# Gated delta recurrence of a hybrid decoder trunk: from 128x128 tiles and pairs of chunks to 32x32 tiles and four chunks in a pipeline

**Profiler page.** How to read it: one execution, slowest core, us unless ns; L and a number is a source line. 1 busy time by engine, 2 the same in 40 slices (tenths; PEclk the granted TensorE clock), 3 DMA queues, 4 the chain that set the end, 5 groups by cost and what they waited for, 6 DMA issues and landing times. The chain is left out here.

```text
span 3022.1 us, 45985 instructions
## 1 busy us (share of the span) xinstructions
PE 2854.6 (94%) x18498; PEld 2741.4 (91%) x18498; DVE 1542.6 (51%) x2304; ACT 962.2 (32%) x1691; POOL 583.8 (19%) x321
## 2 busy tenths in 40 slices
PE   6999988979999999999989999996899999999997
PEld 5999978859999999999979888884899999999996
DVE  4057434346753444443482577774676434444436
ACT  3325534425411111111152456663451111111113
POOL 1212134400122222222200121210003222222210
PEclk8999989979999999999999999997999999999999
DMA  4111100033321111111141221214332111111103
GB/s 146 51 43 36 30 10 0 1 91 107 108 71 55 42 42 42 42 42 51 32 134 31 66 90 59 90 56 152 119 108 70 43 55 42 42 42 42 42 14 114
DMA packets 183492, 184.96 MB, mean 61 GB/s; under 512 B 10469, under 2 KB 168549, under 8 KB 183296
## 3 DMA queue, kind: packets, MB, share of 16 engines
q1 hardware_dynamic: 183380, 183.45, 19.3%
HBM read 151.13 MB, written 32.57 MB: 61 GB/s over the span
## 5 line engine op out<-in xcount | busy, mean ns | idle before, releaser
L1560 DVE TENSOR_TENSOR acc<-acc,ps 128x1032 f32<-128x1032 f32 x144 | 177.0, 1229 | 231.9 <-PE ps L124 231.9
L1964 PE MATMUL ps<-mix_in0hi,in0wh 128*128 128x344 f32 x600 | 197.1, 329 | 13.1 <-POOL mix_in0lo L247 7.9
L124 PE MATMUL ps<-midlo,rest0wh 128*128 128x344 f32 x984 | 209.1, 321 | 0.0
L124 PE MATMUL ps<-mix_out1lo,rest1wh 128*128 128x344 f32 x984 | 209.0, 321 | 0.0
L124 PE MATMUL ps<-midhi,rest0wl 128*128 128x344 f32 x984 | 208.6, 320 | 0.0
L124 PE MATMUL ps<-mix_out1hi,rest1wh 128*128 128x344 f32 x984 | 208.6, 320 | 0.0
L124 PE MATMUL ps<-midhi,rest0wh 128*128 128x344 f32 x984 | 208.5, 320 | 0.0
L124 PE MATMUL ps<-mix_out1hi,rest1wl 128*128 128x344 f32 x984 | 208.5, 320 | 0.0
L1964 PE MATMUL ps<-mix_in0lo,in0wh 128*128 128x344 f32 x600 | 192.5, 321 | 0.0
L1964 PE MATMUL ps<-mix_in0hi,in0wl 128*128 128x344 f32 x600 | 192.4, 321 | 0.0
L124 PEld LDWEIGHTS ps<-midhi,rest0wl 128*128 128x128 f32 x984 | 165.6, 188 | 0.0
(11 more groups left out here) (508 smaller groups left out, 6917.4 us busy)
## 6 DMA issues: line engine op xcount, KB each, us to landing
wraw<-in_w_ffn_gate SPq DMA_DIRECT2D x22, 1024.0 KB, 5.3
wraw<-in_w_ffn_up SPq DMA_DIRECT2D x22, 1024.0 KB, 5.3
wraw<-in_w_ffn_down SPq DMA_DIRECT2D x22, 1024.0 KB
wraw<-x_scratch SPq DMA_DIRECT2D x96, 172.0 KB, 3.0
x_scratch<-acc SPq DMA_DIRECT2D x72, 172.0 KB, 2.9
wraw<-in_w_in_even SPq DMA_DIRECT2D x24, 512.0 KB, 3.8
wraw<-in_w_in_odd SPq DMA_DIRECT2D x24, 512.0 KB, 4.6
sr_page<-in_cache_k SPq DMA_DIRECT2D x16, 512.0 KB, 4.1
```

The costliest lines, as they stand in the source:

```text
L124: ins = pe.matmul(ps[:, 3 * r + c, 0:CH], w, h[:, c * CH:(c + 1) * CH], start=first and n == 0, stop=last and n == 2)
L1560: dve.tensor_tensor(a, a, region(T.ps, m % 2), ALU.add).then_inc(collected, 1)
L1964: ins = pe.matmul(bank(n, c), w[n % 2][:, k, :], cut(h[:, k, :], c), start=first and m == 0, stop=final and m == 2)
```

**Old kernel.**

| | us |
|---|---|
| median of 3 runs | 3022.91 (3021.74 to 3024.07) |
| the profiled execution | 3023.94 |
| its span in the profile | 3022.1 |
| TensorE busy with matmuls | 2854.6 (94%) |
| weight loads | 2741.4 (91%) |
| VectorE | 1542.6 (51%) |
| ScalarE | 962.2 (32%) |
| GpSimd | 583.8 (19%) |

**Reference program.**

```
A   = where(strict, beta * decay * (k k^T), 0)
rhs = beta * (v - eG * (k S))
U   = triangular_solve(A + I, rhs)          # unit lower triangular
o   = eG * (q S) + ((q k^T) * decay) U
S   = eG[-1] * S + (k * w_end)^T U          # carried to the next chunk
```

**Patch.** The inversion works on 32x32 blocks for block sizes 1 to 16 (`SMALL` = 5 masks, of which the first needs no matmul), on four diagonal tiles of the array at once by `tile_position`, for four heads. T (`tc`) and T transposed (`ttc`) lie in one tile `turns`; `merge` makes both products into one bank (`pair`) and one VectorE subtraction of 256 columns renews both, so `turn_merged` and `move_tt` are gone. VectorE's own 32x32 transpose makes the first `tc`. Two steps with tiles of 32 and 64 (`off_32`, `merge_32`, `off_64`, `merge_64`) join the blocks into the 128x128 `tt`, which is zero below. ScalarE gathers the diagonal blocks (`compact`); GpSimd multiplies them by five masks in one operation (`mask`) and scales keys, values and queries in place; the copies into `tiles` and `rows` are gone. The gates are spread with 32 rows of selector in place of 64.

The pair loop becomes eleven unrolled rounds. In a round four chunks are at work: f = r + 3 in its front part, y = r + 2 in levels 1 to 4, z = r + 1 in the 32 and 64 steps and `keys`, r in `solve`, `outer` and `output`. TensorE's order is in the diff. VectorE's order is differences(f), take_u(r), update(y, 1), scores(f), take_32(z), new_state(r), update(y, 2), key_scores(f), query_scores(f), update(y, 3), take_64(z), update(y, 4), place(y), first(f). ScalarE's is move_p1(y, 1), move_p5(z), decay(f), move_p1(y, 2), move_p6(z), move_p1(y, 3), compact(f), move_p1(y, 4), take_output(r), take_keys(f), move_w2(z), take_values(f).

```diff
-    LV = 7
-    UP = LV - 1
+    B = 32
+    SMALL = 5
+    NB = P // B
...
+        pt = sb("pt", [P, 4, H, P])
+        lc, am = sb("lc", [P, H, B]), sb("am", [P, 2, SMALL, H, B])
+        turns = sb("turns", [P, 3, 2, H, B])
+        tc, ttc = turns[:, :, 0], turns[:, :, 1]
+        p1, p5 = sb("p1", [P, H, B]), sb("p5", [P, H, B])
+        ta, p6 = sb("ta", [P, H, 2 * B]), sb("p6", [P, H, 2 * B])
...
+        small = [T.ps[:, n, 0:H * B].rearrange("p (h n) -> p h n", h=H) for n in range(8)]
+        pair = T.ps[:, 5, 0:2 * H * B].rearrange("p (s h n) -> p s h n", s=2, h=H)
...
+                for j in range(NB):
+                    level = consts[rows(j), C_LEVEL:C_LEVEL + SMALL * P].rearrange("p (l n) -> p l n", l=SMALL)
+                    sp.dma_start(masks[rows(j)], level[:, :, rows(j)]).then_inc(con_in, 16)
+                    sp.dma_start(ident[rows(j)], consts[rows(j), C_ID + B * j:C_ID + B * j + B]).then_inc(con_in, 16)
...
+                def spread_gates(c):
+                    if c:
+                        pe.wait_ge(decayed, 5 * c)
+                        pe.wait_ge(beta_used, c)
+                    if c > 3:
+                        pe.wait_ge(o_moved, c - 3)
+                        pe.wait_ge(s_updated, c - 3)
                     for h in heads:
+                        for half in range(2):
+                            r = slice(32 * half, 32 * half + 32)
+                            pe.matmul(bank[1 - half][:, h, :], sel[r, H * half + h, :], gates[r, cols(c)],
+                                      start=True, stop=True)
+                    if c:
+                        pe.wait_ge(v_taken, c)
+                    pe.transpose(T.ps[:, 2, 0:64], gates[:, cols(c)], T.ident[0:64, 0:64]).then_inc(spread, 1)
...
+                def off_block(c, l):
+                    pe.wait_ge(updated, SMALL * c + l)
+                    pe.wait_ge(masked, c + 1)
                     for h in heads:
+                        for j in range(NB):
+                            ins = pe.matmul(small[4][rows(j), h, :], am[rows(j), c % 2, l, h, :], tc[rows(j), c % 3, h, :],
+                                            start=True, stop=True, tile_position=(B * j, B * j))
+                    ins.then_inc(p1_made, 1)
+                def merge(c, l):
+                    pe.wait_ge(p1_moved, (SMALL - 1) * c + l)
+                    pe.wait_ge(updated, SMALL * c + l)
                     for h in heads:
+                        for j in range(NB):
+                            pe.matmul(pair[rows(j), 0, h, :], ttc[rows(j), c % 3, h, :], p1[rows(j), h, :],
+                                      start=True, stop=True, tile_position=(B * j, B * j))
                     for h in heads:
+                        for j in range(NB):
+                            ins = pe.matmul(pair[rows(j), 1, h, :], p1[rows(j), h, :], ttc[rows(j), c % 3, h, :],
+                                            start=True, stop=True, tile_position=(B * j, B * j))
+                    ins.then_inc(merged, 1)
+                def off_32(c):
+                    pe.wait_ge(updated, SMALL * c + SMALL)
+                    if c:
+                        pe.wait_ge(tt_done, c)
                     for h in heads:
+                        for j in (0, 2):
+                            ins = pe.matmul(small[6][rows(j + 1), h, :], lt[rows(j), c % 3, h, rows(j + 1)],
+                                            tc[rows(j), c % 3, h, :], start=True, stop=True, tile_position=(B * j, B * j + B))
+                    ins.then_inc(p5_made, 1)
+                def merge_32(c):
+                    pe.wait_ge(p5_moved, c + 1)
+                    pe.wait_ge(updated, SMALL * c + SMALL)
                     for h in heads:
+                        for j in (0, 2):
+                            pe.matmul(small[6][rows(j), h, :], p5[rows(j + 1), h, :], ttc[rows(j + 1), c % 3, h, :],
+                                      start=True, stop=True, tile_position=(B * j + B, B * j))
+                        ins = pe.matmul(small[6][rows(1), h, :], ttc[rows(1), c % 3, h, :], p5[rows(1), h, :],
+                                        start=True, stop=True, tile_position=(B, B))
+                    ins.then_inc(r5_made, 1)
+                def off_64(c):
+                    pe.wait_ge(r5_moved, c + 1)
                     for h in heads:
+                        ins = pe.matmul(wide[rows(2, 2), h, :], lt[rows(0, 2), c % 3, h, rows(2, 2)], ta[rows(0, 2), h, :],
+                                        start=True, stop=True, tile_position=(0, 2 * B))
+                    ins.then_inc(p6_made, 1)
+                def merge_64(c):
+                    pe.wait_ge(p6_moved, c + 1)
                     for h in heads:
+                        ins = pe.matmul(wide[rows(0, 2), h, :], p6[rows(2, 2), h, :], tt[rows(2, 2), c % 2, h, rows(2, 2)],
+                                        start=True, stop=True, tile_position=(2 * B, 0))
+                    ins.then_inc(r6_made, 1)
...
+                def outer(c):
+                    pe.wait_ge(u_moved, c + 1)
+                    if c + 3 < NCHUNK:
+                        pe.wait_ge(beta_used, c + 4)
...
+                for r in range(-3, NCHUNK):
+                    z, y, f = r + 1, r + 2, r + 3
+                    has_r, has_z, has_y, has_f = (0 <= c < NCHUNK for c in (r, z, y, f))
+                    if has_f:
+                        spread_gates(f)
+                    if has_y:
+                        off_block(y, 1)
+                    if has_z:
+                        off_32(z)
+                    if has_r:
+                        solve(r)
+                    if has_y:
+                        merge(y, 1)
+                    if has_f:
+                        key_key(f)
+                    if has_z:
+                        merge_32(z)
+                    if has_y:
+                        off_block(y, 2)
+                    if has_r:
+                        outer(r)
+                    if has_y:
+                        merge(y, 2)
+                    if has_z:
+                        off_64(z)
+                    if has_f:
+                        key_query(f)
+                    if has_y:
+                        off_block(y, 3)
+                    if has_r:
+                        output(r, heads[0:2])
+                    if has_y:
+                        merge(y, 3)
+                    if has_z:
+                        merge_64(z)
+                    if has_r:
+                        output(r, heads[2:4])
+                    if has_y:
+                        off_block(y, 4)
+                    if has_f:
+                        turn_keys(f)
+                    if has_y:
+                        merge(y, 4)
+                    if has_z:
+                        keys(z)
+                    if has_f:
+                        turn_values(f)
             @block.vector
             def _(dve):
...
+                def first(c):
+                    dve.wait_ge(masked, c + 1)
+                    dve.tensor_tensor(ttc[:, c % 3], over(ident[:], H), am[:, c % 2, 0], ALU.subtract).then_inc(turned, 1)
+                    dve.wait_ge(turned, c + 1)
+                    dve.transpose(tc[:, c % 3].rearrange("p h n -> p (h n)"), ttc[:, c % 3].rearrange("p h n -> p (h n)")
+                                  ).then_inc(updated, 1)
+                def update(c, l):
+                    dve.wait_ge(merged, (SMALL - 1) * c + l)
+                    dve.wait_ge(updated, SMALL * c + l)
+                    dve.tensor_tensor(turns[:, c % 3], turns[:, c % 3], pair, ALU.subtract).then_inc(updated, 1)
+                def place(c):
+                    x = c % 2
+                    dve.wait_ge(updated, SMALL * c + SMALL)
+                    for j in range(NB):
+                        dve.tensor_copy(tt[rows(j), x, :, rows(j)], ttc[rows(j), c % 3])
+                    for j in range(2):
+                        dve.tensor_copy(ta[rows(j), :, rows(j)], tc[rows(j), c % 3])
+                def take_32(c):
+                    x = c % 2
+                    dve.wait_ge(r5_made, c + 1)
+                    for j in (0, 2):
+                        dve.tensor_scalar(tt[rows(j), x, :, rows(j + 1)], small[6][rows(j)], -1.0, None, ALU.mult)
+                    dve.tensor_scalar(ta[rows(1), :, rows(0)], small[6][rows(1)], -1.0, None, ALU.mult).then_inc(r5_moved, 1)
+                def take_64(c):
+                    dve.wait_ge(r6_made, c + 1)
+                    dve.tensor_scalar(tt[rows(0, 2), c % 2, :, rows(2, 2)], wide[rows(0, 2)], -1.0, None, ALU.mult
+                                      ).then_inc(tt_done, 1)
...
+                def new_state(c):
+                    x = c % 2
+                    dve.wait_ge(s_made, c + 1)
+                    dve.wait_ge(decayed, 5 * (c + 1))
...
+                def compact(c):
+                    act.wait_ge(lt_done, c + 1)
+                    if c:
```

(65 more changed lines are left out.)

388 lines of the change are left out of this document (164 added, 224 removed).

**Outcome.**

| | before | after |
|---|---|---|
| median | 3022.59 us (3021.74 to 3024.07, 4 runs) | 2977.41 us (2969.06 to 2980.10, 4 runs) |
| the profiled execution | 3023.94 | 2980.10 |
| its span | 3022.1 | 2978.3 |

A forecast was written before the change was run, and what follows sets the result against it. TensorE's own work was taken to bound the kernel. The recurrence stage falls from 237.9 to 212.6 us (-25.3), start +0.8, end -1.6: -26 from the median 3022.91 gives 2997 us, range 2968 to 3062.

The forecast's parts named there:

- the one switch: TensorE's tile form changes 20 times a round, at 0.18 us each (ends 0.1 and 0.3): 3.6 us a round.
- The start and end: Stage's edges: first matmul 0.8 us later from more DMAs, next stage 1.6 us sooner because the state is ready before the output.
- the price of the small records: 32x32 matmuls on TensorE, levels 1 to 4: 0.0255 us a record taken from L3454, 9.8 us a chunk; lower end 0.013.
- rival 2: Small records run faster, at 0.013 us, and VectorE's chain at the round's end then shows: 2972 us; chance 0.09.
- The tight place: VectorE's end of a round: update 4, place and first end 3.2 us after merge 4, next off_block due at 3.1.
- The allowance of 5 us for uncovered hand-offs: Added to the rounds' 207.6 us, for one in eight of 32 hand-off pairs of 1.36 us not covered.
- the forecast's rounds: Stage times: round -3 10.0 us, -2 19, -1 20.8, five full ones 122, then 20.4, 9.2 and 6.2.
- the signs that the prediction named: Full round near 24.4 us, off_block 0.8, merge 1.6, switch 0.2, TensorE busy nearly throughout, clock 1.0, last matmul near 600.
- Rival 3: Small tiles in off_block and merge do not run side by side, 0.064 us a record: 3128 us; chance 0.10.
- the turn of the sign: Price of a small record from which the forecast gain of 26 us is gone: 0.033 us.
- Rival 4: TensorE's clock falls to its lower level in the rounds: 3077 us, by halves 3037; chance 0.11.
- Rival 5: Pipeline does not cover its hand-offs, as four engines each keep one fixed order: 36 us more, 3033 us; chance 0.12.

The follow-up runs named there:

- experiment 2: Changed kernel with VectorE doing first before place, and place moved into the next round behind differences: 2944.79 us, ratio 0.9746 to the kernel before.
- experiment 1: Changed kernel with VectorE doing first ahead of place at the round's end, nothing else changed: 2953.95 us, ratio 0.9766 to the kernel before.
- experiment 4: Changed kernel with off_block and merge going through four heads of one tile before the next tile: 3035.65 us, ratio 1.0033 to the kernel before.
- experiment 10: Changed kernel's operations with every engine taking one chunk after the other, no overlap of chunks: 3098.97 us, ratio 1.0255 to the kernel before.
- experiment 6: experiment 2 with VectorE turning the factor itself and merge's second product removed: 2945.98 us, ratio 0.9742 to the kernel before.
- experiment 9: experiment 6 with 128 long-met waits added on ScalarE and 64 on VectorE in the set-up block: 2948.03 us, ratio 0.9741 to the kernel before.
- 5: experiment 2 with 128 long-met waits added to ScalarE's part of the set-up block: 2943.12 us, ratio 0.9730 to the kernel before.

**Why the prediction was right, and where its sizes were off.**

**The sign and the place were right**: 45 us faster by the medians, where 26 were forecast; the gain is in the recurrence stage, it comes from TensorE's work, and the one switch read costs 0.19 us where 0.18 was taken. The start and end were counted at -0.8 us together; from the parts that stand outside the 185.0 they are -2.0 (54.9 less the 52.9 between 237.9 and 185.0).

**The step whose size was wrong is the price of the small records**, "this price decides the case". It was taken as 0.0255 us and is 0.0084. L3454's records have 128 columns, these have 32; the prediction let the count of columns lower its price at most by half (0.013), and even that end was too high. Scaled by columns the same row would have given 0.0064. By 424 records the measured price takes 7.3 us off a full round: 24.4 - 7.3 = 17.1, and round 0 took 17.2, the rounds of experiment 2 16.8. So what happened is rival 2, which had a chance of 0.09, and its second half as well: VectorE's chain at the round's end shows.

**The second term that was mis-sized is `place`.** The tight place was named, at 3.2 us against 3.1, with copies at 0.28. The four into `tt` took 0.65 on average, so that TensorE waited 17 us (18.9 less the 1.9 that stay in experiment 1), and the lower clock after a wait added half as much or more; experiment 2 prices the two together at 23 us from round 0 on, 29 with the ramp of that profile. The row that the 0.28 came from, L2702, is a copy out of PSUM, in a stretch where GpSimd did nothing; these copies lie in SBUF and ran beside GpSimd. The allowance of 5 us for uncovered hand-offs stood for the wrong thing: the hand-offs at the levels are covered (2.4 us in all for p1).

**How the errors add up**, against the forecast's rounds: round -3 2.6 us shorter and round -2 also 2.6, round -1 1.7 longer (clock 0.50), rounds 0 to 3 82.0 against 97.6, rounds 4 to 7 56.7 against 60.2, the allowance 5: together 27.6 us less than 212.6. Then 10.5 us came back in the later stages, for which the sum had no term. Without them the kernel would have been near 2967, just under the range. That the median lies inside it is in part luck: the records' price alone takes 58 us (8 x 7.3) off the forecast, and what the sum did not have at its size, `place` beside GpSimd with the low clock behind it, and the later stages, put most of it back. Of the signs that the prediction named only the price of a switch came out: `off_block`'s 32 records took 0.27 us and not 0.8, `merge`'s 64 0.54 and not 1.6, TensorE was not busy throughout, the clock stood at 0.85 to 0.92 in three of the rounds, and the last matmul ended at 571.8, not near 600.

**The rivals.** Rival 3, small tiles not side by side, is false for this order of loops, though all four tiles write into one PSUM bank, and true in part for the order of experiment 4, at 0.022 us a record and not 0.064. The prediction put the turn of the sign at 0.033; it came at 0.022 because the clock fell too. Rival 4, the clock, is true in part: 0.50 or 0.82 in round -1, 0.85 to 0.92 in the rounds that wait, 1.00 in experiment 2 where nothing waits. In the full rounds of this order it goes with the wait. It need not: in experiment 4 it stood at 0.50 through a round in which TensorE was never idle, which is what rival 4 feared, and no run shows what decides there. Rival 5 is false for the hand-offs between levels, with four chunks in flight; experiment 10 shows what stands behind it, 118 us of stage. But its sign, idle time before `off_block` charged to VectorE's turns, did appear, and so did its reason, one fixed order on an engine, at one point: `place` ahead of `first`. The sign could not tell the two apart; experiment 1 does.

**The part after which the change is named** brings nothing: the second product in place of VectorE's turn costs 6.5 to 6.8 us in the stage from round 0 on in the changed kernel (13 by the medians, with the better clock of the sample stage). With `place` moved it costs 4.0 in the stage in experiment 6, nothing in experiment 9 at a lower clock, and the medians (2944.79, 2945.98 and 2948.03) can't tell the two forms apart. The gain comes from the small tiles, taken in turn over four places, and from the overlap of chunks: small tiles place by place lose 12 us against the kernel before, and small tiles one chunk at a time lose 76 (experiments 4 and 10). Two combinations were not run, the pipeline with 128x128 tiles and small tiles on pairs of chunks. As an estimate, the first could have gained at most the 24 us for which TensorE stood idle in the stage before (237.9 less 213.6), under half of what the change gained there.

**What stays open.** The idle 5 us on ScalarE goes with a shift of its code (5) and that on VectorE likewise (9), and an instruction packet moves at 1846.0 to 1846.2, inside ScalarE's idle time, with the DMA engines 80% busy from 1842 to 1848 (32% in the six microseconds before). The Trainium skill, "Runtime: NRT & Kernel Launch", section "Instruction fetch mechanics", says that a branch out of the window that is loaded has to wait for its target to be fetched. The runs agree with that; which packet belongs to which engine they do not show, and no run moved the branch alone. Why the clock of the sample stage and of the ramp differs from profile to profile is open too. The best plain version is that of experiment 2, one call moved: 78 us under the kernel before and 33 under the changed one; 5 and 6 can't be told from it.

**What to carry to other kernels.**

Price a small matmul by its columns and by the order in which it visits the array's places: with the places in turn it cost a third of the nearest known row, place by place nearly that row again. Put the operation that TensorE waits for first in its engine's order, ahead of copies that have a whole round, and keep short VectorE copies in SBUF away from GpSimd's long products. Where TensorE is otherwise full a wait can cost half as much again, or more, through the lower clock after it (4.3 to 5.0 us a round here for a wait of 2.8). And take a second profile before a ramp or a clock is read from one.

**What the runs showed of the hardware that was not expected.**

- f32 matmuls of 32x32 weights and 32 columns, on four diagonal places in turn, start every 0.0084 us at the full clock (0.014 at half: 32 of L2353 from 480.16 to L2357 at 480.61); place by place, eight on each, every 0.022.
- A VectorE copy of 32x128 from SBUF to SBUF takes 0.219 us alone and up to 1.21 beside GpSimd; a subtraction of two SBUF tiles of 128x128 0.29 and 1.11.
- The granted clock of one stretch of one kernel differs between executions: round -1 stood at 0.50 in one profile of the changed kernel and at 0.82 in the other. And it can stay low under load: in experiment 4 it was 0.50 through 36.6 us in which TensorE was never idle, and 1.00 in the next round, of the same work.
- An engine stood for 4 to 5.5 us in an unchanged stage, waiting for nothing that the profile shows, and no longer did when 64 or 128 waits, long met, stood ahead of that code.
